# Zero-padded low query parts, a step-zero selector, and the probability scaling moved from GpSimd to ScalarE

**Profiler page.** The page is one execution under the profiler, slowest core; times in us unless marked ns, Lnnn a source line. Parts: engine busy times, 40 slices in busy tenths (PEclk is TensorE's granted clock), DMA queues, the critical chain, the costliest instruction groups (busy, mean ns, idle before and its releaser), DMA issues.

```text
span 401.9 us, 4851 instructions; the slowest of 8 cores (395.8 to 401.9 us)
## 1 busy us (share of the span) xinstructions
PE 373.1 (93%) x1734; PEld 295.4 (73%) x1734; DVE 312.8 (78%) x349; ACT 249.9 (62%) x356; POOL 95.0 (24%) x76
## 2 busy tenths in 40 slices
PE   6699999999999989999998899978979999999974
PEld 6588778888888668777777688845767888888853
DVE  2667423756777987998699999959998999899873
ACT  1578433736537646356765988635667776778761
POOL 2388100000041741311535100136363000000001
PEclk9699999999999989999999999996989999999999
DMA  7999410830241893345646689999988999999951
GB/s 186 337 335 331 167 55 0 261 106 0 104 158 58 272 293 110 110 147 173 201 144 206 182 229 328 253 318 329 317 311 284 303 337 335 343 316 330 333 192 52
DMA packets 25544, 88.91 MB, mean 221 GB/s; under 512 B 2984, under 2 KB 3240, under 8 KB 25512
## 3 DMA queue, kind: packets, MB, share of 16 engines
q1 hardware_dynamic: 23616, 84.42, 65.2%
q10 hardware_dynamic: 1904, 4.18, 3.8%
HBM read 88.06 MB, written 0.52 MB: 220 GB/s over the span
## 4 chain that ended last, share of the span: by engine, by line
PE 42%; DVE 24%; DMA 15%; ACT 8%; issue 7%; POOL 2%; SPq 0%; DVEq 0%; POOLq 0%; ACTq 0%
DVE w_lo L963 13%; DMA raw<-in_weights 8%; DMA raw_heads<-in_weights 7%; PE acc L388 5%; PE acc L389 5%; PE acc L390 5%; PE acc L1435 4%; PE acc L1441 4%; PE acc L1438 4%; PE turn_ps L1507 3%; ACT w_hi L741 3%; DVE fk L1037 2%; ACT fk L826 2%; PE pv_ps L1385 2%; PE wide L1417 2%
## 5 line engine op out<-in xcount | busy, mean ns | idle before, releaser
L963 DVE TENSOR_TENSOR w_lo<-raw,w_hi 128x1024 fp32r<-128x1024 f32 x72 | 103.7, 1468 | 14.3 <-ACT w_hi L741 13.7
L741 ACT ACTIVATE w_hi<-raw 128x1024 fp32r<-128x1024 f32 x74 | 75.6, 1056 | 12.6 <-DMA raw<-in_weights 11.6
L963 DVE TENSOR_TENSOR w_lo<-raw_heads,w_hi 128x1024 fp32r<-128x1024 f32 x46 | 56.1, 1256 | 6.2 <-ACT w_hi L741 5.5
L741 ACT ACTIVATE w_hi<-raw_heads 128x1024 fp32r<-128x1024 f32 x47 | 47.5, 1053 | 8.8 <-DMA raw_heads<-in_weights 8.2
L388 PE MATMUL acc<-w_hi,xg 128*128 128x512 f32 (+1 forms) x80 | 31.1, 388 | 6.3 <-DVE w_lo L963 6.3
L1294 POOL TENSOR_TENSOR prob<-prob,inv 128x1024 f32<-128x1024 f32 x11 | 20.9, 1896 | 54.5 <-DVE inv L1089 54.5
L389 PE MATMUL acc<-w_lo,xg 128*128 128x512 f32 (+1 forms) x80 | 30.8, 385 | 0.0
L390 PE MATMUL acc<-w_hi,xg 128*128 128x512 f32 (+1 forms) x80 | 30.8, 384 | 0.0
L963 DVE TENSOR_TENSOR w_lo<-raw_keys,w_hi 128x1024 fp32r<-128x1024 f32 x18 | 28.7, 1614 | 1.8 <-ACT w_hi L741 1.8
L1435 PE MATMUL acc<-w_hi,hT_hi 128*128 128x512 f32 x88 | 29.2, 414 | 0.0
L1441 PE MATMUL acc<-w_lo,hT_hi 128*128 128x512 f32 x88 | 28.1, 401 | 0.0
(11 more groups left out here) (232 smaller groups left out, 861.7 us busy)
## 6 DMA issues: line engine op xcount, KB each, us to landing
raw<-in_weights SPq DMA_DIRECT2D x74, 512.0 KB, 8.7
raw_heads<-in_weights SPq DMA_DIRECT2D x47, 512.0 KB, 11.4
raw_keys<-in_weights SPq DMA_DIRECT2D x19, 512.0 KB, 5.2
raw<-in_x_rows SPq DMA_DIRECT2D x8, 512.0 KB, 13.0
x_in<-in_x_blocks SPq DMA_DIRECT2D x6, 512.0 KB, 13.4
gate_bias<-in_b_branch ACTq DMA_DIRECT2D x6, 256.0 KB, 6.4
x_in<-in_x_blocks SPq DMA_DIRECT2D x4, 256.0 KB, 10.0
raw<-in_mem_rows SPq DMA_DIRECT2D x2, 512.0 KB, 5.9
```

The lines of the kernel that those rows point to most:

```text
L741: act.activation(out, in_, ACT.Copy).then_inc(signal, 1)
L963: dve.tensor_tensor(out, whole, f32(high), ALU.subtract).then_inc(signal, 1)
```

**Starting point.**

| | before |
|---|---|
| time, median of 3 | 407.99 us (406.74 to 408.74) |
| span of the profiled execution, slowest core | 401.9 us |
| PE busy | 373.1 us (93%) |
| DVE busy | 312.8 us (78%) |
| ACT busy | 249.9 us (62%) |
| POOL busy | 95.0 us (24%) |
| DMA | 88.91 MB, mean 221 GB/s |
| DMA share, 235 to 300 us / 300 to 402 us | 1.00 / 0.85 |

**Computes.**

```python
# fox: 8 heads x 64, causal, with a cumulative log-forget bias
sc = einsum('bqhd,bkhd->bhqk', qi, k) * scale
bias = cqi[..., :, None] - cum_k[:, :, None, :]
p = softmax(where(mask, sc + bias, -inf))
out = einsum('bhqk,bkhd->bqhd', p, v)
# swa: 8 heads x 64 over 256 keys with a learned sink: p = exp(sc - m) / denom
# mem: 4 heads x 128 over 256 memory tokens: p = softmax(sc)
```

**Modification.** The tile of the low query parts gets 128 rows for each of the 8 heads, cleared once at the start, with the queries written into the head's 64 rows; its matmul then spans 128 rows instead of 64. The selector keeps one column per head, and the matmul reads that column 128 times with step zero. The multiplication by the inverse sums leaves GpSimd's program, and ScalarE does it, one activation per head, in a step that stands behind the splits of weight pieces that follow the exponentials.

```diff
--- before.py
+++ after.py
@@ -335,6 +335,7 @@
             self.add("exp", u)
             self.add("norm", u)
             self.fill()
+            self.add("scale", u)
 
         self.add("score", u)
         self.add("max", u)
@@ -444,10 +445,10 @@
     stat = sb("stat", [P, 16])
     rstd_rows = sb("rstd_rows", [P, S])
     key_bias = sb("key_bias", [P, S], F32R)
-    sel = sb("sel", [P, HEADS, P], F32R)
+    sel = sb("sel", [P, HEADS], F32R)
     q_nat = sb("q_nat", [P, HALF])
     fq_hi = sb("fq_hi", [P, HEADS, P], F32R)
-    fq_lo = sb("fq_lo", [P, 4, P], F32R)
+    fq_lo = sb("fq_lo", [P, HEADS, P], F32R)
     k_raw = sb("k_raw", [P, 2, HALF])
 
     diag = k_raw[:].rearrange("p h (a n) -> p h a n", a=4)
@@ -777,7 +778,7 @@
                     copy(ident_bf[:], const("ident"), ready)
                     copy(tri_bf[:], const_early("tri"), ready)
                     copy(band_bf[:], const_early("band"), ready)
-                    copy(sel[:], const("sel").unsqueeze(2).to_broadcast([P, HEADS, P]), ready)
+                    copy(sel[:], const("sel"), ready)
                     act.wait_ge(wf_ready, 1)
                     copy(wf[:, :, 0:HEADS], const_early("w_flog").rearrange("p (k h) -> p k h", k=KD), wf_hi_done)
             elif kind == "v_keep":
@@ -862,6 +863,14 @@
                 if UNITS[u][0] == "swa":
                     act.wait_ge(sink_added, UNITS[u][1] + 1)
                     act.activation(sink_exp[:, u % 2, :], sink_arg[:, u % 2, :], ACT.Exp).then_inc(sink_exped, 1)
+            elif kind == "scale":
+                u, = a
+                G, keys = heads_of(u)
+                act.wait_ge(inverted, u + 1)
+                for n in range(G):
+                    p = prob[:, u % 2, keys * n:keys * (n + 1)]
+                    last = act.activation(p, p, ACT.Identity, scale=inv[:, u % 2, n:n + 1])
+                last.then_inc(normed, 1)
             elif kind == "pv_keep":
                 u, = a
                 act.wait_ge(pv_done, u + 1)
@@ -970,6 +979,8 @@
 
         dve.memset(f32(wf[:]), 0.0).then_inc(wf_ready, 1)
         dve.memset(f32(key_bias[:]), 0.0).then_inc(bias_cleared, 1)
+
+        dve.memset(f32(fq_lo[:]), 0.0)
         dve.wait_ge(small_loaded, 16)
 
         for kind, *a in steps:
@@ -1123,7 +1134,7 @@
                 if name == "fq":
                     for odd in range(2):
                         own = slice(HD * odd, HD * (odd + 1))
-                        last = dve.tensor_tensor(fq_lo[own, :, :], turned_queries(n)[own, :, :],
+                        last = dve.tensor_tensor(fq_lo[own, odd::2, :], turned_queries(n)[own, :, :],
                                                  f32(fq_hi[own, odd::2, :]), ALU.subtract)
                     last.then_inc(turn_lo, 1)
                     continue
@@ -1286,13 +1297,6 @@
                 pool.tensor_tensor(q_nat[:].rearrange("p (j a d) -> p a j d", j=4, a=2),
                                    sq_cos[:].rearrange("p (a j) d -> p a j d", a=2),
                                    sq_sin[:].rearrange("p (a j) d -> p a j d", a=2), ALU.add).then_inc(sq_rope, 1)
-            elif kind == "norm":
-                u, = a
-                G, keys = heads_of(u)
-                p = prob[:, u % 2, :].rearrange("p (g n) -> p g n", g=G)
-                pool.wait_ge(inverted, u + 1)
-                pool.tensor_tensor(p, p, inv[:, u % 2, 0:G].unsqueeze(2).to_broadcast([P, G, keys]), ALU.mult)\
-                    .then_inc(normed, 1)
             elif kind == "mem_scale":
                 t, = a
                 whole = slot_of(("mem_t", t)).rearrange("p (k n) -> p k n", k=4)
@@ -1341,7 +1345,6 @@
             if u:
                 pe.wait_ge(exped, exps_before[u])
             if branch == "fox":
-                b, rows = n // 2, slice(HD * (n % 2), HD * (n % 2 + 1))
                 if n == 0:
                     pe.wait_ge(turn_lo, made("fq"))
                     pe.wait_ge(k_lo_done, 8)
@@ -1351,9 +1354,9 @@
                     cut = slice(HALF * h, HALF * (h + 1))
 
                     pe.matmul(wide[:, h, :], fq_hi[:, n, :], fk[:, n, cut], start=True, stop=False)
-                    pe.matmul(wide[:, h, :], fq_lo[rows, b, :], fk[rows, n, cut], start=False, stop=False)
-
-                    mm = pe.matmul(wide[:, h, :], sel[:, n, :], key_bias[:, cut], start=False, stop=(h == 0))
+                    pe.matmul(wide[:, h, :], fq_lo[:, n, :], fk[:, n, cut], start=False, stop=False)
+
+                    mm = pe.matmul(wide[:, h, :], sel[:, n:n + 1].to_broadcast([P, P]), key_bias[:, cut], start=False, stop=(h == 0))
                 mm = pe.matmul(wide[:, 1, HALF - P:HALF], ident_bf[:], tri_bf[:], start=False, stop=True)
             elif branch == "swa":
                 if n == 0:
```

**Estimate beforehand.** TensorE was taken to bound the kernel first, VectorE's splits from about 195 us, the weight stream behind 235 us. 408.0 minus 3.5 (TensorE) minus 1.5 (VectorE) gave 403.0 us, range 398.5 to 408.5.

**Effect.** The kernel needs nearly the same time, 0.49% less.

The changed kernel takes 403.81 us (median of 20 runs, 401.32 to 405.64), the kernel before 405.64 us (20 runs, 403.59 to 412.23; the 407.99 us shown at the start was the median of its first three). The ratio is 0.9951, with a 95% interval from 0.9932 to 0.9971: some 2 us faster, where 5 us were forecast. On a second chip, on which the last three experiments ran too, the changed kernel took 410.52 us against 412.69 us, with a ratio of 0.9947 (0.9923 to 0.9972). The ratios, and the medians given for the second chip, take only runs in the faster of two states of the chip, so a ratio differs a little from that of the two medians on the first. The span of the profiled execution is 401.2 us, against 401.9 us.

The account below looks back on a forecast made before the run.

Parts of the forecast that it names:

- the case that had been given a chance of 0.16: Whole kernel: the time stays within 0.5% of the kernel before, chance 0.16.
- the one with 0.74: Whole kernel: faster than the kernel before by over 0.5%, chance 0.74.
- The matmul gap: Fox scores on TensorE: 0.38 us excess per half, 5.4 us over seven units; padding gives back 3.5 us.
- All of that lies on the path: TensorE, never idle between 143 and 193 us: the 3.5 us from padding all shorten the kernel.
- VectorE's contention: Attention stretch: low splits slowed beside GpSimd's multiplications; some 10 us busy time freed, 1.5 us gained between 205 and 235 us.
- ScalarE has room for them: ScalarE takes 8 passes of about 1.1 us and 12 of 0.48 us, being 8 of 15 us busy during fox.
- The rival named in the prediction: Last three units: scaling behind up to three splits delays transposes and splits 2 us each; about 411 us (slower case 0.10).
- The weight stream: Bounds the kernel behind 235 us; waiting for slots, it moves forward with the rest as raw slots open earlier.

Follow-up runs that it names:

- the last three experiments: Against the kernel before: the changed kernel again, 0.9947; with GpSimd normalising in the last three units, 0.9899; with scaling there behind two splits, 0.9904.

**Why the prediction was right in direction and too large in size.**

The prediction had the kernel 5.0 us faster: 3.5 us from TensorE, where the 64-row matmul of the fox scores was to stop holding up its neighbours, and 1.5 us from VectorE, freed of GpSimd's multiplications; ScalarE was to have room for them. Measured were 1.8 us by the medians, a ratio of 0.9951. In what follows the fox stretch is the time from VectorE's maximum of unit 0 to that of unit 8, the first with four heads, and the last units are the time from there to the third write of the gates.

**The time came out near by luck.** The 403.0 us forecast and the 403.81 us measured lie close because the forecast started from 408.0 us, the median of three runs, and the kernel before took 405.64 us over twenty. The gain is about a third of the forecast one, and at just under 0.5% it falls into the case that had been given a chance of 0.16, not into the one with 0.74.

**The matmul gap: right, and larger than taken.** The whole excess of 0.38 us in each half of a unit's scores went, 1.09 to 0.71 us, where about two thirds were counted on. The forecast did not know whether the 64 rows or the selector caused it. The runs changed both together and do not part them; the selector read with step zero shows no cost, as the trio is as short as an ordinary one. That the 64 rows are the cause is made likely by the scores of the second branch in the changed kernel, which read no selector: there three 64-row matmuls and one on 128 rows, each over 256 columns, start over 0.76 us, where four on 128 rows take 0.48 us. The Trainium skill, "TensorEngine Tiling (Array Packing)", Key Properties, says that changing the tiling mode drains TensorE; by that rule a 64-row matmul between 128-row ones pays on both sides. The trace of before agrees for the two passages, with starts 0.33 and 0.42 us apart where the padded ones stand 0.23 to 0.24 us apart. The third distance, 0.34 us, lies between two 128-row matmuls, and the rule by itself does not account for it.

**"All of that lies on the path": wrong as an account of the padding by itself.** TensorE never idled between 143 and 193 us before, and the step taken was that whatever it saves is saved. But VectorE stood close behind. With the padding and selector alone the fox stretch fell from 61.20 to 59.31 us, because each low split still took 2.01 us beside GpSimd's multiplications, and TensorE then waited for exponentials that waited for VectorE's maximum. With the scaling alone it fell to 59.55 us. With both it fell to 55.84 us, 5.4 us, where the two alone add up to 3.5 us. It is in part chance that this is also about the whole excess counted in the gap, 14 times 0.38 us. On the cores shown, the change won 2.8 us up to unit 3, and the scaling alone won 2.5 us there, the padding alone 0.4 us; from unit 3 on it won 2.6 us, where the padding alone won 1.5 us and the scaling alone lost 0.8 us.

**VectorE's contention: right, but its gain came elsewhere.** Its low split fell from 2.02 to 1.24 us when GpSimd's multiplications left, and stayed at 2.01 us with them in place. The 1.5 us were to come back between 205 and 235 us, where TensorE idled. They came back in the first fox units instead, and in no run were the last units shorter than the 41.47 us of before. The Trainium skill, "SBUF — State Buffer", SBUF: two separate sides, says that a VectorE instruction with two SBUF inputs and a GpSimd instruction that reads SBUF block each other for a whole instruction; the traces agree as far as the means go: the low split, which reads both its inputs from SBUF, took 2.02 us with the multiplications of 1.90 us beside it and 1.24 us without them.

**"ScalarE has room for them": the step that failed.** The sum counted the 12 passes of 0.48 us as work that fits, by a share of busy time taken from the fox stretch. What costs is their place. In the last three units nothing stands between the exponentials and the scaling, so ScalarE waits for the inverse sums, scales for 1.7 us, and only then makes the high part of the next weight piece, for which VectorE has idled 2.7 us, three times over. TensorE's pieces come later in turn. The stretch of these units went from 41.47 to 45.32 us, and 3.9 of the 5.4 us won before it were lost. This is the main cause of the small gain. It was shown three ways: with the scaling alone moved, the last units took 44.88 us; with GpSimd doing the last three units they took 42.20 us and the kernel 0.9899 (0.9868 to 0.9930) of the time before; with all scaling on ScalarE but two splits ahead of it there, they took 43.08 us and the kernel 0.9904 (0.9883 to 0.9924), against 0.9947 for the changed kernel on the same chip. The last of these leaves ScalarE's work as it is, so it is the place in the order that cost most of the 3.9 us.

**The rival named in the prediction had the mechanism in part.** It feared ScalarE in the last three units, 2 us each, from scaling that stands *behind* up to three splits and holds up the transposes and the splits after it. The scaling stood *ahead* of all of a unit's splits, and VectorE waited for the first of them. The size, 3.9 us over three units, was near the 6 us feared, but it did not outweigh the fox stretch.

**The weight stream: it moved forward, as forecast.** A lead kept through the last unit reached the end: with GpSimd doing the last three units, 4.6 us less up to the third gate went with a time 4.4 us lower.

**What to carry to other kernels.**

When work moves to an engine with idle time, look at what stands behind it in that engine's order, in every stage: here the same scaling cost 0.2 to 0.6 us per unit behind two splits (42.07 to 43.21 against 41.47 us over three units) and 1.3 us ahead of them (45.32 us). When two engines are both nearly full, easing one shows little until the other is eased too (1.9 and 1.7 us alone, 5.4 us together), so try the parts in pairs before dropping one. Mark three or four fixed instructions along the program and take the differences between them: two stretches of opposite sign lay behind a change of half a per cent.

**What the runs showed of the hardware that was not expected.**

A matmul on 64 rows between two on 128 rows, each over 512 columns, cost 0.38 us more for the three than three on 128 rows with a step-zero selector, 1.09 against 0.71 us: half as much again. Three on 64 rows and one on 128 rows over 256 columns, without a selector, start over 0.76 us, where four on 128 rows take 0.48 us. The step-zero read of one selector column as the 128 x 128 stationary operand cost nothing that shows in the starts. On the second chip the mean granted clock over the changed kernel was 0.905 to 0.918 of full speed, on the first 0.965 to 0.980, and it took 410.52 us there and 403.81 us on the first. Yet on the slowest cores its stretches up to the third gate agree within 0.1 us on the two chips. The difference lies behind them: between 300 and 400 us the granted clock was 0.84 on the second chip and 0.95 on the first.
